# A 128-row expert table turned into one register row by TensorE and VectorE instead of by a write to memory and a read back

**Trace summary.** The page is one execution under the profiler, slowest core; times in us unless marked ns, Lnnn a source line. Parts: engine busy times, 40 slices in busy tenths (PEclk is TensorE's granted clock), DMA queues, the critical chain, the costliest instruction groups (busy, mean ns, idle before and its releaser), DMA issues.

```text
span 1140.0 us, 14282 instructions
## 1 busy us (share of the span) xinstructions
PE 1096.6 (96%) x5292; PEld 447.6 (39%) x5292; DVE 294.4 (26%) x802; ACT 175.0 (15%) x347; POOL 34.1 (3%) x51
## 2 busy tenths in 40 slices
PE   7999999999999999999999999999999999999997
PEld 4468887633333333333333333333333333333332
DVE  5987153241111111111111111111111111111111
ACT  3434430120111111111111111111111111111110
POOL 5120010000000000000000000000000000000000
PEclk9999999999999999999999999999999999999999
DMA  7745499999999999999999999999999999999996
GB/s 217 192 143 117 111 304 367 367 374 388 427 429 428 427 431 427 430 428 428 430 427 429 427 429 429 427 431 426 430 429 428 429 427 430 428 429 430 426 427 265
DMA packets 63578, 435.13 MB, mean 382 GB/s; under 512 B 19856, under 2 KB 28096, under 8 KB 38592
## 3 DMA queue, kind: packets, MB, share of 16 engines
q1 hardware_dynamic: 57776, 433.17, 93.0%
q0 software_dynamic: 608, 1.34, 0.5%
q10 hardware_dynamic: 5168, 0.27, 0.3%
HBM read 432.01 MB, written 1.57 MB: 380 GB/s over the span
## 4 chain that ended last, share of the span: by engine, by line
PE 60%; DMA 39%; DVE 0%; issue 0%; ACT 0%; SPq 0%; DVEq 0%
DMA arena<-in_w_up 38%; PE bank L1072 24%; PE bank L1117 9%; PE bank L642 5%; PE bank L680 5%; PE bank L626 3%; PE bank L1016 2%; PE bank L1001 2%; PE bank L955 2%; PE bank L879 1%; PE bank L864 1%; PE bank L852 1%; DMA arena<-in_w_in 1%; PE bank L812 1%; PE bank L943 1%; PE bank L785 0%
## 5 line engine op out<-in xcount | busy, mean ns | idle before, releaser
L1072 PE MATMUL bank<-arena 128*64 128x512 f32 x2048 | 452.8, 594 | 30.3 <-DMA arena<-in_w_up 29.9
L1072 PEld LDWEIGHTS bank<-arena 128*64 128x64 f32 x2048 | 143.7, 137 | 332.2 <-issue 271.5
L1117 PE MATMUL bank<-arena 128*64 128x512 f32 x1024 | 226.8, 595 | 0.0
L1828 DVE TENSOR_SCALAR arena<-bank 128x256 f32<-128x256 f32 x64 | 27.2, 424 | 501.0 <-PE bank L1072 501.0
L1117 PEld LDWEIGHTS bank<-arena 128*64 128x64 f32 x1024 | 70.7, 137 | 133.9 <-issue 133.1
L1387 ACT ACTIVATE arena<-arena 128x256 f32<-128x256 f32 x64 | 26.6, 417 | 452.0 <-DVE arena L1829 452.0
L626 PEld LDWEIGHTS bank<-arena 128*128 128x128 f32 (+1 forms) x450 | 49.3, 143 | 85.8 <-issue 81.1
L626 PE MATMUL bank<-arena 128*128 128x128 f32 (+1 forms) x450 | 74.8, 290 | 6.0 <-DMA arena<-in_x 4.8
L1016 PE MATMUL bank<-arena 64*128 64x512 f32 x256 | 63.9, 616 | 0.7 <-ACT arena L1395 0.7
L1001 PE MATMUL bank<-arena 128*64 128x512 f32 x248 | 60.1, 605 | 0.0
L642 PE MATMUL bank<-arena 128*128 128x512 f32 x128 | 57.5, 610 | 1.1 <-DMA arena<-in_w_in 1.1
(11 more groups left out here) (295 smaller groups left out, 521.6 us busy)
## 6 DMA issues: line engine op xcount, KB each, us to landing
arena<-in_w_up SPq DMA_DIRECT2D x125, 2048.0 KB, 25.5
arena<-in_w_down SPq DMA_DIRECT2D x63, 2048.0 KB, 26.8
arena<-in_w_in SPq DMA_DIRECT2D x16, 1024.0 KB, 5.7
arena<-in_w_up SPq DMA_DIRECT2D x5, 1024.0 KB, 7.8
arena<-in_w_out SPq DMA_DIRECT2D x4, 1024.0 KB, 8.7
arena<-in_w_proj_ssm SPq DMA_DIRECT2D x8, 256.0 KB, 5.7
arena<-in_w_proj_att SPq DMA_DIRECT2D x2, 1024.0 KB, 9.4
arena<-in_w_down SPq DMA_DIRECT2D x2, 1024.0 KB, 31.1
```

The source lines that it names most:

```text
L1072: last = pe.matmul(B[n][64 * h:64 * h + 64, :], xg[:, 2 * j + r, :], rows[r][2 * h + n], start=False, stop=(j == order[-1] and r == 1), sk ...
L1117: last = pe.matmul(B[3][64 * n:64 * n + 64, :], (actT_last if last_block else actT)[:, k % 4, k // 4, :], dn_w[parity][k // 4][:, k % 4, 5 ...
L1828: TS(part(glu_t, n), v[:, 0], LIMIT, None, ALU.min)
```

**Timings so far.**

- median of three runs: 1140.87 us (1139.33 to 1141.35)
- the profiled execution: 1141.78 us, span 1140.0 us
- PE busy: 1096.6 us, 96% of the span
- weight loads of PE: 447.6 us, 39%
- DVE, ACT, POOL busy: 294.4 us (26%), 175.0 us (15%), 34.1 us (3%)
- DMA queue of SP: 433.17 MB, 93.0% of 16 engines' span
- DMA queue of POOL: 1.34 MB, 0.5%
- granted TensorE clock: 1.00

**Task.**

```python
logits = xf @ w_router + b_router            # 256 tokens x 32 experts
top_v, top_i = lax.top_k(logits, 4)
top_w = softmax(top_v)
# for each expert e and the tokens routed to it:
hup = xb @ w_up[e] + b_up[e]                 # 1024 -> 2048
glu, lin = min(hup[:, 0::2], 7), clip(hup[:, 1::2], -7, 7)
act = glu * sigmoid(1.702 * glu) * (lin + 1)
y   = act @ w_down[e] + b_down[e]            # 1024 -> 1024, weighted by top_w and added to its tokens
```

**Modification.** The scratch tensor, the integer tile `table_i`, DVE's cast and POOL's write and read are taken out. The last instruction on `tabf` (L1894) signals `table` itself, without the wait for its own end that followed it. In PE's block 0, behind `turn_rows` and ahead of the wait for `aT2`, three products with the identity matrix turn the three columns of `tabf` into three rows of 128 numbers in partition 0 of bank 5. DVE copies these 384 numbers into `table_row`, cast to integers and in the old order, after its part of block 0. `table_in` is now counted to 1 by this copy, and PE waits for it ahead of `weighted_biases` too, since that overwrites bank 5.

```diff
-        table_dram = nc.dram_tensor("table_scratch", (P, 3), I32, kind="Internal").ap()
...
-        table_i = at(203.4375, 4).bitcast(I32)
...
-            sp.wait_ge(s["table_in"], 16)
+            sp.wait_ge(s["table_in"], 1)
...
-            pool.wait_ge(s["table"], 1)
-            pool.dma_start(table_dram, table_i[:, 0:3]).then_inc(s["dram_out"], 16)
-            pool.wait_ge(s["dram_out"], 32)
-            pool.dma_start(table_row[0:1, :], table_dram.rearrange("(o q) c -> o (q c)", o=1))\
-                .then_inc(s["table_in"], 16)
...
                 pe.wait_ge(s["gT"], 1)
                 pe.wait_ge(s["bd_in"], 32)
+                pe.wait_ge(s["table_in"], 1)
...
+            def turn_table():
+
+                pe.wait_ge(s["table"], 1)
+                for n in range(3):
+                    last = pe.matmul(B[5][0:1, P * n:P * n + P], tabf[:, n:n + 1], ident, start=True, stop=True,
+                                     skip_group_check=True)
+                last.then_inc(s["table_ps"], 1)
...
                     up_bias(b + 1)
                     turn_rows(b + 2)
+                if first:
+                    turn_table()
                 pe.wait_ge(s["aT2"], b + 1)
...
-            link(TS(tabf[:, 2:3], tabf[:, 2:3], 4.0, None, ALU.subtract))
-            dve.tensor_copy(table_i[:, 0:3], tabf[:, 0:3]).then_inc(s["table"], 1)
+            TS(tabf[:, 2:3], tabf[:, 2:3], 4.0, None, ALU.subtract).then_inc(s["table"], 1)
             dve.wait_ge(s["loop_z"], 1)
             dve.wait_ge(s["gT_ps"], 1)
             dve.tensor_copy(gwT[0:2 * E], B[3][0:2 * E, 0:TOK]).then_inc(s["gT"], 1)
             expert_block(0, None, (1, 0))
-            dve.wait_ge(s["table_in"], 16)
+            dve.wait_ge(s["table_ps"], 1)
+            dve.tensor_copy(table_row[0:1].rearrange("o (b c) -> o c b", c=3),
+                            B[5][0:1, 0:3 * P].rearrange("o (c b) -> o c b", c=3)).then_inc(s["table_in"], 1)
+            dve.wait_ge(s["table_in"], 1)
```

More of the change, by code:

```diff
@@ L61 @@
  sig act aT2_ps aT2 ysb summed up_used dn_used bup_used dsel fin fin_out wr_in loop_z u_turn
- ahead_in up_tail dn_tail wg gated first_rows row_left row_right cT g1_in gate_ps out_ps rank routed o_read row_used up_half warm""".split()
+ ahead_in up_tail dn_tail wg gated first_rows row_left row_right cT g1_in gate_ps out_ps rank table_ps routed o_read row_used up_half warm""".split()
 def mixer_and_experts(nc, a, out):
@@ L1129, in _ @@
             expert_block(0, 0, first=True)
-            pe.wait_ge(s["table_in"], 16)
+            pe.wait_ge(s["table_in"], 1)
             fourth_last = pe.value_load(table_row[0:1, 2:3], min_val=E - 4, max_val=E + EXTRA - 3)
@@ L1398, in _ @@
             expert_block(0)
-            act.wait_ge(s["table_in"], 16)
+            act.wait_ge(s["table_in"], 1)
             fourth_last = act.value_load(table_row[0:1, 2:3], min_val=E - 4, max_val=E + EXTRA - 3)
```

**Effect.** Run time stayed within half a per cent, up by 0.12%.

The changed kernel takes 1142.47 us (median of 22 runs, 1140.06 to 1144.09) against 1141.39 us for 22 runs of the kernel before. The ratio is 1.0012 with a 95% interval of 1.0006 to 1.0017, that is 1.4 us more (0.7 to 1.9); the two medians by themselves differ by 1.1 us. The forecast was 1141.5 us, 0.67 us more, with a range of 1139.4 to 1143.0. Of the 0.9 us by which the median lies above the forecast, 0.5 us is the kernel before itself, whose median rose from 1140.87 to 1141.39 us as its runs grew from 3 to 22. The three products measure 0.75 us in the trace, near the lower end of the interval; the two profiled executions differ by 0.48 us (1142.26 against 1141.78).

What follows compares the result with a forecast made beforehand. The end was taken to be set by a gapless train of weights whose start waits for PE in block 0. The products' 0.67 us, all else 0, added to the median of 1140.87 gave 1141.5 us, range 1139.4 to 1143.0.

Steps and rivals of the forecast that it cites:

- The start of the train sets the end, and block 0 sets the start: Weights run without a gap from 284 us; PE's delay in block 0 lengthens the dry time before and moves the end.
- The chain: Chain of waits: PE alone to 457 us, then alternating with w_up transfers, PE again from 1060 us.
- Three products, 0.67 us, no cover: PE, block 0, between turn_rows and the down products: six records, 0.67 us (0.18 to 1.1), all on the path.
- The trip was worth nothing, and nothing was in its way: Table's write and read: hidden, 0 us; rival that they were in the way: 1140.3 us at best, chance 0.09.
- The copy, 0.55 us and hidden: DVE's copy of 384 numbers takes 0.55 us, ends about 249.7 us, hidden with 6.3 us to spare.
- the train isn't moved: Rival: PE's lead over the weights, 284 to 457 us, takes up its delay; time stays 1140.9 us; chance 0.15.
- full DMA behind it: Argument that the DMA engines are full from 284 us on, at 428 GB/s, whether PE waits or not.
- late copy: Rival: DVE's copy takes over 6.9 us, PE waits before weighted_biases, further time counts in full; slower, chance 0.08.
- a factor of 15: Argument against the late copy: how far its price per number was said to lie from the nearest row's 1.6 ns.
- the example of 25 ns a number: Late copy worked through: the copy takes 9.6 us, 2.7 us over its cover, giving 1144.2 us.

Runs made afterwards that it cites:

- biases_later: Kernel before, with PE's four products of weighted_biases moved from the end of block 0 to the end of block 2; 1141.61 us, ratio 1.0001.
- biases_later_again: The kernel of biases_later once more, alone with the kernel before; 1140.05 us against 1141.36, ratio 0.9991.
- trip_and_products: Changed kernel with the table's write to memory and read back put in again, into a row nobody uses; 1142.26 us, ratio 1.0005.
- columns_64: Changed kernel with 64 columns of the table instead of 128, so a copy of 1x192; 1142.87 us, ratio 1.0007.

**Why the prediction was right.**

*The start of the train sets the end, and block 0 sets the start:* shown for delays. Three, 15 and 33 products in block 0 (0.74, 3.36 and 7.29 us by trace) gave 1.4, 3.4 and 7.4 us by time, and b stayed within 792.05 to 792.30 us in these kernels. In the other direction it is not shown in full: taking 2.06 us out of block 0 gave 0.1 us more and 1.0 us less by time (biases_later and biases_later_again). The chain was read incompletely: between 688.20 and 800.42 us it is PE alone too, and not in turns with weights. The conclusion stands, since the DMA engines move 429 GB/s from 690 to 800 us as well.

*Three products, 0.67 us, no cover:* the mechanism was right, the size a little low: 0.75 us. The records are 0.11 us each, as in the row with the same columns. The three doses (6, 30 and 66 records in 0.75, 3.37 and 7.30 us) fit 0.109 us a record and about 0.09 us once, and this second term was missed; no run shows what it is. One column of weights didn't make the records cheaper.

*The trip was worth nothing, and nothing was in its way:* shown for the transfers by putting them in again. That DVE had waited 1.8 us for the row is settled by the changed kernel itself: its DVE begins block 1 0.96 us earlier, and its a is still longer by the products' price alone (0.74 of 0.75 us). POOL's queue had 544 packets instead of 608, and no stage is shorter.

*The copy, 0.55 us and hidden:* it takes 0.67 us, done at 249.84 us instead of 249.7, with 6.2 us left. DVE's block 1 begins at 254.15 us; the forecast was 253.9.

*Rival "the train isn't moved":* wrong in block 0, and only in part right in block 2, where 3 us of a delay are taken up. The prediction's argument "full DMA behind it" was not enough by itself; how much the queue still had to do at that time decides.

*Rival "late copy":* its point was placed rightly (a wait appears when the row comes after 256 us), but its price, one for one, is half of what it costs, because the clock falls after the wait. Its argument against, "a factor of 15", is the factor of the example of 25 ns a number; the point itself, at 18 ns, lies 11 times above the 1.6 ns of the nearest row.

*Open:* the 1.4 us of the ratio are 0.6 more than the trace's 0.75 us. The interval holds both; the experiments found no second cost (trip_and_products, with the a and b of the changed kernel, lies 0.6 us over before), and they can't exclude one of half a microsecond.

**What to carry to other kernels.**

Where a full train of transfers sets the end, look for the last moment at which it ran dry: work on the chain that leads to that moment, here TensorE's, is paid in full, however small and however busy the engines look, and a transfer that no engine on that chain waits for is cheaper than three short products there. Behind that moment a delay is free only as long as the transfers already issued last, about 3 us in block 2 here. And a wait of TensorE can have a second price: the one of 3.21 us brought its clock down and cost as much again.

**What the runs showed of the hardware.**

- A float32 product of a one-column weight with 128 columns is two records of 0.11 us each, as with 128 columns of weights; a transpose of the same column is one record of 0.11 us (three in 0.33 us).
- A wait of 3.21 us on PE was followed, a microsecond after PE was busy again, by some 7 us with a granted clock below 1.00, most of it at 0.50, which cost another 3.3 us.
- A copy of 384 numbers from a bank into a single partition, written at a stride of three, takes 0.67 us, and one of 192 numbers 0.41 us (columns_64); an operation on 512 numbers in each of 128 partitions takes 0.69.
